# Banks of PSUM in the attention stages of a decoder trunk: three for dense products, three spare, two for scores

### Which function is being tuned?

```python
hcat = x @ w_in                                  # (256, 6662): q, k, v of the branches, forget logits, gates
qa, ka, va, fa, qb, kb, vb, qc, kc, vc, g = split(hcat)
ya = _fox_attention(qa, ka, va, fa + b_f)        # 6 heads of 64, causal, with a forget bias
yb = _dilated_attention(rope(qb), rope(kb), vb)  # 12 query heads, 4 key heads: 3 patterns of window and dilation
yc = _moba_attention(rope(qc), rope(kc), vc)     # 6 heads; with 256 rows plain causal attention
gates = sigmoid(g).reshape(256, 3, 1024)
merged = gates[:, 0] * (ya @ w_pa) + gates[:, 1] * (yb @ w_pb) + gates[:, 2] * (yc @ w_pc)
mix = merged @ w_o
# a dilated pattern (window, dil) lets row i see row j if j <= i, (i - j) % dil == 0 and (i - j) // dil <= window // dil;
# the three patterns of one key head are joined by the softmax over their log sums, which is one softmax over all
```

### What does the change do?

From the fourth chunk of q, k, v columns on, through gates and projections, dense products take banks 0, 1 and 2 in turn. Bank 3 joins 6 and 7 as a spare for that time, and the spares are used in turn. The third pattern of a dilated second tile goes to two spare banks right behind the first two patterns, in the same tick; VectorE masks it there in that tick too. The exponentials of this tile stay in the half tick, as a step of their own.

```diff
--- before.py
+++ after.py
@@ -136,15 +136,22 @@
 
     plan = []
     count = Counts()
-    aux = [0]
     gu_use = [0]
 
     def bank(b):
         return b, count.next(("bank", b))
 
+    spare = [7, 6]
+    dense = [0]
+
     def aux_bank():
-        aux[0] += 1
-        return bank(6 + aux[0] % 2)
+        spare.append(spare.pop(0))
+        return bank(spare[-1])
+
+    def dense_bank():
+
+        dense[0] += 1
+        return bank(dense[0] % 3)
 
     def turn(src, buf, k0, nk, t, dst, dst_k0, ready):
 
@@ -325,14 +332,16 @@
                                    sum_n=count.next("sum") if b == 1 else 0, s2=None)
                 stage_of[k]["qk"] = qk_last[b]
                 plan.append(("scores", stage_of[k], g0 + b, layer))
+                if b == 1 and t:
+                    stage_of[k]["s2"] = [aux_bank(), aux_bank()]
+                    plan.append(("scores2", stage_of[k], g0 + 1))
 
         def half_tick():
             k = tick_at[0] - 1
             if 0 <= k - 1 < len(units) and stage_of[k - 1]["b"] == 1:
                 weigh(stage_of[k - 1])
-            if 0 <= k < len(units) and stage_of[k]["b"] == 1 and stage_of[k]["t"]:
-                stage_of[k]["s2"] = [bank(4), bank(5)]
-                plan.append(("scores2", stage_of[k], g0 + 1))
+            if 0 <= k < len(units) and stage_of[k]["s2"] is not None:
+                plan.append(("late_exp", stage_of[k]))
             if k - 2 == PAIRS[0] * TT - 1:
                 value_products(k - 2)
 
@@ -456,7 +465,9 @@
                 if t == 0:
                     second_norm(4, 0)
         for c in range(2, len(QKV)):
-            use = [bank(2 * (c % 2) + t) for t in range(TT)]
+            if c == 3:
+                spare.insert(0, 3)
+            use = [dense_bank() if c > 2 else bank(t) for t in range(TT)]
             for half in range(2):
                 for t in range(TT):
                     if (c, half, t) in ((2, 1, TT - 1), (3, 1, 0)):
@@ -473,7 +484,7 @@
 
         def gates(b):
             for n in range(2):
-                use = [bank(2 * n + t) for t in range(TT)]
+                use = [dense_bank() for t in range(TT)]
                 for half in range(2):
                     for t in range(TT):
                         mm(at[("gate", b, n, half)], t, ("act", ACT_SLOTS[half]), [(use[t], 0, NW, half == 0, half == 1)],
@@ -489,7 +500,7 @@
         def proj(b):
             for n in range(2):
                 for t in range(TT):
-                    use = bank(2 * n + t)
+                    use = dense_bank()
                     if (b, n, t) == (2, 1, 0):
                         turn_merged(0, 0)
                     mm(at[("proj", b, n)], t, ("y", Y_SLOTS[b]), [(use, 0, NW, True, True)],
@@ -506,6 +517,7 @@
             proj(b)
 
 
+        spare.remove(3)
         wo_use = {}
         for t in range(TT):
             wo_use[t] = [bank(2 * n + t) for n in range(2)]
@@ -993,7 +1005,7 @@
                     act.copy(logf_hi[:, :, :].rearrange("p t (q c) -> p t q c", q=4)[:, :, :, 0:FOX_HEADS],
                              neg_logf[:, :, :].unsqueeze(2).broadcast_to([P, TT, 4, FOX_HEADS])
                              ).then_inc(logf_hi_done, 1)
-                elif kind == "scores" and not (step[1]["b"] == 1 and step[1]["t"]) or kind == "scores2":
+                elif kind == "scores" and not (step[1]["b"] == 1 and step[1]["t"]) or kind == "late_exp":
                     u = step[1]
                     for e, (b, n) in enumerate(u["s2"] or u["s"]):
                         slot = 2 * (u["u"] % 4) + e
@@ -1163,7 +1175,7 @@
                         slot = 2 * (u["u"] % 4) + e
                         pr = prob[u["t"]][e]
                         nm = neg_max[:, slot:slot + 1]
-                        dve.wait_ge(drained[b], n - 1)
+                        dve.wait_ge(drained[u["s"][e][0]], u["s"][e][1])
                         dve.wait_ge(filled[b], n)
                         dve.tensor_tensor_reduce(group_view(pr, GROUPS, w)[:, 2, :], bank[b][:, 0:w],
                                                  dil_mask[:, 2, :], -SCALE, nm, ALU.add, ALU.min,
```

### Where does the old version spend its time?

One profiled execution on the slowest core, in us unless ns is written; L12 is line 12 of the kernel. 1 busy time (PEld: TensorE's weight loads), 2 busy tenths in 40 slices (PEclk: granted clock), 3 DMA queues, 4 the chain that ended last, 5 costly groups with the idle time before them and its releaser, 6 DMA issues.

```text
span 835.3 us, 11276 instructions
## 1 busy us (share of the span) xinstructions
PE 823.9 (99%) x4341; PEld 685.5 (82%) x4341; DVE 528.5 (63%) x757; ACT 437.8 (52%) x621; POOL 55.4 (7%) x105
## 2 busy tenths in 40 slices
PE   8999999999999999999999999999999999999996
PEld 5888878788888888888888888777888888888885
DVE  7654655475776666576767546464676757576764
ACT  4676667554455344434448677765445544435431
POOL 0022230000000000000000414100000000000000
PEclk9999999999999999999999999999999999999999
DMA  8854444566449555655337543436754675656501
GB/s 294 276 187 138 137 140 127 160 229 219 147 151 318 186 184 170 218 184 191 113 117 254 185 147 86 157 117 226 240 190 150 207 247 159 224 171 201 172 31 51
DMA packets 93500, 148.33 MB, mean 178 GB/s; under 512 B 3460, under 2 KB 54916, under 8 KB 93448
## 3 DMA queue, kind: packets, MB, share of 16 engines
q1 hardware_dynamic: 93448, 147.62, 54.0%
HBM read 146.56 MB, written 1.05 MB: 177 GB/s over the span
## 4 chain that ended last, share of the span: by engine, by line
PE 88%; DVE 5%; ACT 3%; DMA 2%; issue 1%; SPq 1%; POOL 0%; POOLq 0%; ACTq 0%; DVEq 0%
PE bank L1387 58%; PE bank L1407 15%; PE bank L1410 8%; DVE w_lo L1093 2%; PE bank L1515 1%; PE bank L1466 1%; DMA raw<-in_w_in 1%; PE bank L1505 1%; PE bank L1424 1%; ACT shared L1005 1%; ACT w_hi L947 1%; PE bank L1367 1%; PE bank L1434 1%; DMA raw<-in_w_up 1%; DVE act_fns L1204 1%
## 5 line engine op out<-in xcount | busy, mean ns | idle before, releaser
L1093 DVE TENSOR_TENSOR w_lo<-raw,w_hi 128x2048 fp32r<-128x2048 f32 (+5 forms) x180 | 310.2, 1733 | 86.2 <-ACT w_hi L947 86.0
L1387 PE MATMUL bank<-w_hi,act_parts 128*128 128x512 f32 (+2 forms) x1120 | 350.3, 384 | 0.3 <-DVE w_lo L1093 0.2
L947 ACT CAST w_hi<-raw 128x2048 fp32r<-128x2048 f32 (+3 forms) x140 | 253.7, 1812 | 105.8 <-PE bank L1410 57.8
L1387 PEld LDWEIGHTS bank<-w_hi,act_parts 128*128 128x128 f32 x1120 | 207.6, 188 | 39.4 <-issue 1.7
L1387 PE MATMUL bank<-w_lo,act_parts 128*128 128x512 f32 (+2 forms) x560 | 211.6, 378 | 0.0
L1407 PE MATMUL bank<-act_parts,w_hi 128*128 128x512 f32 x576 | 144.3, 392 | 1.0 <-DVE y_lo L1100 0.5
L1407 PEld LDWEIGHTS bank<-act_parts,w_hi 128*128 128x128 f32 x576 | 104.4, 189 | 21.0 <-issue 1.3
L1387 PEld LDWEIGHTS bank<-w_lo,act_parts 128*128 128x128 f32 x560 | 105.4, 188 | 16.9 <-issue 0.2
L1387 PE MATMUL bank<-w_hi,y_hi 128*128 128x512 f32 x240 | 94.8, 395 | 0.0
L1387 PE MATMUL bank<-w_lo,y_hi 128*128 128x512 f32 x240 | 93.7, 390 | 0.0
L1387 PE MATMUL bank<-w_hi,y_lo 128*128 128x512 f32 x240 | 93.5, 390 | 0.0
(11 more groups left out here) (134 smaller groups left out, 592.1 us busy)
## 6 DMA issues: line engine op xcount, KB each, us to landing
raw<-in_w_in SPq DMA_DIRECT2D x42, 1024.0 KB, 5.2
raw<-in_w_gate SPq DMA_DIRECT2D x44, 512.0 KB, 4.0
raw<-in_w_up SPq DMA_DIRECT2D x44, 512.0 KB, 5.1
raw<-in_w_down SPq DMA_DIRECT2D x22, 1024.0 KB, 5.0
raw<-in_w_o SPq DMA_DIRECT2D x8, 1024.0 KB, 5.0
raw<-in_w_in SPq DMA_DIRECT2D x8, 768.0 KB, 4.5
raw<-in_w_pa SPq DMA_DIRECT2D x4, 768.0 KB, 4.4
raw<-in_w_pc SPq DMA_DIRECT2D x4, 768.0 KB, 4.4
```

The costliest lines, as they stand in the source:

```text
L947: act.copy(weights(w_hi, i, HI_SLOTS), weights(raw, i, RAW_SLOTS)).then_inc(hi_done, 1)
L1093: dve.tensor_tensor(weights(w_lo, i, HI_SLOTS)[:, cols], weights(raw, i, RAW_SLOTS)[:, cols], weights(w_hi, i, HI_SLOTS)[:, cols].bitcast( ...
L1387: ins = pe.matmul(bank[use[0]][:, 0:width], a, w[:, k, c0:c0 + width], start=start and k == 0 and p == 0, stop=stop and k == nk - 1 and p ...
```

### What were the times without the change?

| | |
|---|---|
| time, median of 3 runs | 836.53 us (836.11 to 837.09) |
| the profiled execution | 837.13 us, span 835.3 us |
| granted TensorE clock | 0.998 of full speed |
| TensorE matmul (PE) busy | 823.9 us, 99% of the span |
| weight load of TensorE (PEld) busy | 685.5 us, 82% |
| VectorE (DVE) busy | 528.5 us, 63% |
| ScalarE (ACT) busy | 437.8 us, 52% |
| GpSimd (POOL) busy | 55.4 us, 7% |
| chain of waits that ended last | PE 88%, DVE 5%, ACT 3%, DMA 2% |

### Faster or slower?

Run time stayed within half a per cent, up by 0.21%.

The changed kernel took 838.07 us (median of 15 executions; 837.50 to 841.11) against 836.47 us (15 executions too, the three of the section above among them): a ratio of 1.0021, 95% interval 1.0014 to 1.0028, 1.6 us slower. The profiled execution of the kernel before, with a span of 835.3 us, was 0.7 us above its median, the changed one (838.03 us, span 836.2 us) was not; so the two spans differ by less than the medians do.

What follows compares the result with a forecast made beforehand. TensorE was taken to bound the attention stages and the whole kernel, with hardly any waiting to win back. Terms: 836.5 - 1.0 + 1.1 + 0.3 = 836.9 us, taken as 836.7 us, range 835.0 to 838.6 us.

Steps and rivals of the forecast that it cites:

- the 0.2 us that the prediction named: Attention stages: the single recorded place where TensorE's dense products wait for another engine, 0.2 us long.
- The shorter group of scores: Second group of dilated scores, four times over two pairs and two layers: joining it saves 0.8 to 1.2 us.
- The other sign that the prediction counted: First dense matmul behind the second group of dilated scores: 0.34 us where the steady run takes 0.24, so 0.10 us saved.
- The start of the fourth chunk in layer 0: Layer 0's fourth chunk starts in bank 1, just filled by the third: TensorE stands there about 1.1 us.
- Three banks for the rest: Elsewhere two dense products or projections lie between a bank's fill and next use; 0.3 us allowed for rare lateness.
- The strongest rival in the prediction: ScalarE and VectorE queues behind weight casts hold banks 0.4 us at ten reuses: 840.5 us; any slower outcome got 0.14.
- The exponentials keep their place: Dilated second tiles: exponentials stay where they were and the third spare bank keeps paired scores from waiting; no cost counted.
- the other three terms: Whole kernel: 1.0 us saved by joined scores, 1.1 us lost at layer 0's fourth chunk, 0.3 us for rare lateness.

### Why the time came out just past no change

**Main cause.** The change made the kernel 1.6 us slower (838.07 against 836.47 us, ratio 1.0021, interval 1.0014 to 1.0028) because two new waits cost more than the shorter scores gave back. The larger: VectorE masked the third dilated pattern, 0.8 us of work, ahead of the reciprocal that ScalarE needed for the unit before, and in each layer TensorE then stood for 1.1 us at transposes of probabilities. The two waits together put it back by 2.0 us against the kernel before, of which 1.6 us is the masks and 0.4 us is time that the first shorter score group of each layer had just gained. With the reciprocal alone put ahead of the masks the kernel took 835.75 us, and both waits were gone. The smaller: in layer 0 the fourth chunk of columns started in the bank that the third had just filled, 0.87 us; with the rotation begun one bank further alone it took 837.13 us. With both mended it took 834.48 us, 1.9 us less than the kernel before.

**What bounds the attention stages.** TensorE was read as the bound, with next to no waiting to win back. That was nearly right. The recorded waits of TensorE in the kernel before come to 3.1 us, none of it in these stages: beside the 0.2 us that the prediction named they are 0.8 us at dense products of the SwiGLU, which it passed over, and 2.1 us in the first 18 us. What the list does not show is a short wait at transposes of probabilities, 0.22 us in each layer (0.28 us with the slower first transpose behind it): the transposes began at 114.46, where the matmul ahead of them had begun at 114.01 and takes 0.23 us. And the banks alone, with the third pattern left in the half step, brought no gain and cost 1.0 us (837.48 against 836.45 us), nearly all of it at that one chunk.

**The shorter group of scores.** The prediction allowed 0.2 to 0.3 us for each of four breaks in the dense stream, 1.0 us in all. The mechanism was right and the size too small: the start of the following matmuls moved by 0.20 us for one tile of a layer and 0.49 us for the other, 1.4 us in all. With the waits mended these two terms were the same, and the transposes between them came 0.28 us earlier as well, so that a layer gained 1.0 us. The smaller 0.20 us belongs to the tile whose third pattern stood next to value products before, so that a break between blocks of small matmuls was saved; the larger belongs to the one that stood between two dense products. The Trainium skill, page "TensorEngine Tiling (Array Packing)", section "Key Properties", says that changing the tiling mode drains TensorE. The trace agrees in kind at the way in: scores are matmuls of 64 rows, and from the last dense matmul, of 128 rows, to the first score it took 0.32 us (118.62 to 118.94), where from a dense matmul to a transpose of 128 rows it took 0.23 us:

```profile
55.13 0.39 PE L1387 MATMUL bank<-w_hi,act_parts 128*128 128x512 f32 x1
55.36 0.60 PE L1434 MATMUL bank<-tables,stage 128*128 128x128 f32 x4
55.71 0.48 PE L1387 MATMUL bank<-w_hi,act_parts 128*128 128x512 f32 x1
56.03 0.39 PE L1387 MATMUL bank<-w_lo,act_parts 128*128 128x512 f32 x1
```

The other sign that the prediction counted is not one of the tiling: the first dense matmul behind scores took 0.34 us to its successor where 0.24 us is the run, but behind these transposes it took 0.32 us too. It was lost behind both kinds of block, and joining the two groups saved it because one block fell away.

**The start of the fourth chunk in layer 0.** Foretold from the order of banks and one line of the timeline at 1.1 us, it measured 0.87 us. The copy out of the third chunk ended at 41.02 in the kernel before, but it had been queued behind a cast of weights that ran until 40.07, as the weights had landed late in that execution; in the changed one that cast began 1.4 us earlier and the copies followed their product without it. The wait was the copies themselves and the way to them. So 1.1 us came near 0.87 us by luck: it was read from a row whose lateness had another cause. The kernel with the banks alone lost the same at that place, 0.86 us.

**Three banks for the rest.** An allowance of 0.3 us stood for rare lateness of ScalarE and VectorE between a fill and the next use of its bank. No such wait appears anywhere else in the list. (The copies of 0.4 us that it was weighed against are those of 256 columns in the same trace; the one of six columns took 0.2 us.) The strongest rival in the prediction, some ten late reuses of dense banks and 840.5 us, did not come about.

**The step that failed.** "The exponentials keep their place": they kept it in the list of steps, not in time. The prediction weighed what TensorE would wait for at its banks and had no term at all for the masks that VectorE now does earlier. But 0.81 us more lay between the first patterns' mask and the reciprocal (2.35 us before, 3.16 us after); ScalarE waited for it (idle 0.99 us before, 1.44 us after), its exponentials came 1.39 us later on the clock, of which 0.57 us was lateness from the fourth chunk and before; and a whole unit further on its scaling ended at 115.8 where TensorE was ready about 1.1 us sooner. In the kernel before that chain had no slack: the scaling ended at 114.41 and the transposes began at 114.46. The Trainium skill, page "PSUM — Partial Sum Buffer", section "Engine vs sequencer instructions", says that the queues of ScalarE and VectorE are strictly first in, first out. The trace agrees: the reciprocal, at 106.19, needed only exponentials that had ended at 97.4, and still ran behind both masks and two splits.

**The sum.** Forecast: 836.5 - 1.0 + 1.1 + 0.3, taken as 836.7 us with no change as the likeliest outcome. Measured in the trace: - 1.4 + 0.9 + 2.0, a net of 1.5 us. The missing 2.0 us is the term that was not there. The measured time still lay inside the range of 835.0 to 838.6 us, and that was in part luck: the other three terms were together 0.9 us too dear (0.4 for the shorter scores, 0.2 for the fourth chunk, 0.3 for the allowance) and hid nearly half of it. The ratio of 1.0021 lies 0.01% past the edge of no change, on the side that was given a chance of 0.14, and its interval has that edge inside.

**What stays open.** With the masks put back into the half step alone, the kernel took 839.04 us, as value products then waited 1.4 us in each layer for a spare bank that the late masks held. Whether that arrangement would be good with a fourth spare bank was not tried. Nor was the early reciprocal in the kernel before, without the change; how much of the 1.9 us it would bring there alone is not known, the short waits of 0.28 us a layer being the part that the traces point to.

### What carries over to other kernels?

When work is moved between steps, look at what it now stands in front of on its own engine, even an idle one, and follow that item to the next place where TensorE takes its result: a start that coincides with the end of its input (114.41 and 114.46 here) says that there is no room. Put short items that others wait for (a reciprocal of 0.15 us) ahead of long ones. And with banks in rotation, write down at each seam which use held the bank last, where a rotation begins above all: one index made 0.9 us.

### What did the runs show of the hardware?

Breaking a stream of dense 128-row matmuls for a small group of 64-row scores cost more than the group's own work: the third pattern's six matmuls took 0.35 us at the end of a longer group (the score group grew from 0.91 to 1.26 us), but 0.86 us from the matmul ahead of them to the one behind in the middle of dense products, of which that matmul accounts for 0.23 us; the first dense one behind lost another 0.1 us, as it did behind transposes. A pair of score matmuls, each of 64 rows by 256 columns and in its own half of the array, cost 0.12 us from pair to pair, half of the 0.23 us of one dense matmul of 128 rows by 512 columns.

Busy time does not tell which kernel is faster: TensorE's recorded busy time fell by 1.4 us (823.9 to 822.5 us) while the kernel became slower, as the new waits lie outside it. And a short wait can hide under it: the kernel before began the transposes at 114.46, 0.22 us after TensorE was ready, but the modelled end of the matmul ahead, 114.01 + 0.39 = 114.40, leaves only 0.06 us of idle time. The Trainium skill, page "Perfetto Trace Analysis", section "Identifying the Most-Contended Engine", warns that the busy share of matmuls is no good measure of nearness to the peak; here the starts of equal matmuls in two traces gave the account that the shares did not.
